# Order of TensorE's work by slack, LayerNorm's channel sums partly on GpSimd, and a fourth convolution buffer

### What does this kernel compute?

```python
def rms_norm(z, g):
    zf = z.astype(jnp.float32)
    zf = zf * lax.rsqrt(jnp.mean(zf * zf, axis=-1, keepdims=True) + NORM_EPS)
    return (zf * g.astype(jnp.float32)).astype(z.dtype)

def conformer_conv(h, w_pw1, w_dw, b_dw, ln_g, ln_b, w_pw2):
    a = h @ w_pw1
    a1, a2 = jnp.split(a, 2, axis=-1)
    g = a1 * jax.nn.sigmoid(a2)
    y = lax.conv_general_dilated(g, w_dw[:, None, :], ...) + b_dw   # depthwise, width 31
    yf = y.astype(jnp.float32)
    mu = jnp.mean(yf, axis=-1, keepdims=True)
    var = jnp.mean(jnp.square(yf - mu), axis=-1, keepdims=True)
    yf = (yf - mu) * lax.rsqrt(var + NORM_EPS) * ln_g + ln_b
    y = (yf * jax.nn.sigmoid(yf)).astype(h.dtype)
    return y @ w_pw2

for l in range(DEPTH):          # 4
    # even l: pooling and windowed attention;  odd l: conformer_conv
    x = x + g1 * mixer(modulate(rms_norm(x), sh1, sc1))
    x = x + g2 * sq_relu_mlp(modulate(rms_norm(x), sh2, sc2), w1[l], w2[l])
return rms_norm(x, final_g)
```

### What was edited?

The S matmuls run for chunks 3 and 7 only. GpSimd adds chunks 0 to 3, and then 4 to 7, of the convolution's output (ya) and of its squares (qa) in pieces of H's own memory for that tile, so they wait for that tile's last A matmul; By on VectorE is gone, and the two banks are taken from chunk 3 on. Three of the norms (the first two of the program and the last) are summed by eight matmuls straight from bf16 squares, without GpSimd. The scratch reload has four buffers (NG) in place of three. In the Plan, TensorE first looks, in the same priorities, only at units whose inputs have been there for a stated slack (SLACK: 6.0 us for modulation, 2.5 for B, 1.0 for st, 0.3 to 0.5 otherwise), and takes any ready unit if there is none; some modelled durations are longer. The clause on scarce banks compares with SCARCE = -1, a count that no set of free banks has. The order of the units changes on every engine with the Plan.

```diff
+def by_ones(l, nrm, ti):
+
+    return (l, nrm, ti) in ((0, 0, CTX), (0, 0, 0), (DEPTH, 0, 3))
...
-        s["S"].append(("S",) + x)
+        if x[2] % 4 == 3:
+            s["S"].append(("S",) + x)
...
-        pool["ad"] += [("ad",) + n + (k,) for k in range(6)]
+        if not by_ones(*n):
+            pool["ad"] += [("ad",) + n + (k,) for k in range(6)]
...
-        dve["By"].append(("By",) + x)
+        if x[2] % 4:
+            pool["ya"].append(("ya",) + x)
+            pool["qa"].append(("qa",) + x)
...
+BQ_AFTER = {2: 1, 3: 2, 4: 3, 5: 3, 6: 5, 7: 6}
+NG = 4
...
-            out.append(("POOL", ("ad",) + u[1:] + (5,)))
+            out.append(("ACT", ("sq",) + u[1:] + (7,)) if by_ones(*u[1:]) else ("POOL", ("ad",) + u[1:] + (5,)))
...
-            out += [("DVE", ("By",) + u[1:]), ("ACT", ("Bq",) + u[1:])]
+            out += [("POOL", ("ya",) + u[1:]), ("POOL", ("qa",) + u[1:])]
...
-            out.append(("ACT", ("Bi",) + u[1:]))
+            out += [("ACT", ("Bi",) + u[1:]), ("PE", ("A", l, u[2], 7))]
+            if u[3] in BQ_AFTER:
+                out.append(("POOL", ("qa", l, u[2], BQ_AFTER[u[3]])))
...
+        elif k in ("ya", "qa"):
+            out += [("ACT", ("Bi" if k == "ya" else "Bq",) + u[1:]), ("PE", ("A", l, u[2], 7))]
+            if u[3] == 7:
+                out.append(("PE", ("S", l, u[2], 3)))
...
-    if k == "rp" or (k in ("pv", "S") and u[3] > 0):
+    if k == "rp" or (k == "pv" and u[3] > 0) or (k == "S" and u[3] == 7):
...
-      "POOL": {"nm": 1.31, "ad": 1.31, "load": 0.85, "consts": 3.0, "taps": 1.7},
+      "DVE": {"s1": 0.7, "s2": 0.75, "mod": 0.17, "ab": 0.5, "nm": 0.85, "fo": 0.88, "K": 1.4, "Q": 1.4, "rp": 0.7, "U": 0.7, "bd": 0.7, "mk": 0.74,
+              "dn": 0.7, "fi": 0.7, "O": 0.75, "A": 0.7, "w4": 1.25, "lnv": 2.1, "lnp": 1.4, "C": 0.75},
+      "POOL": {"nm": 1.31, "ad": 1.4, "ya": 1.4, "qa": 1.4, "load": 0.85, "consts": 3.0, "taps": 1.7},
...
-DMA = {"x": 8.4, "pwf": 1.1, "rope": 2.1, "zero": 1.0, "A": 0.6, "ld": 2.3, "fo": 2.1, "load": 7.2, "consts": 3.0, "taps": 0.9}
-LANDS = 1.6
...
+DMA = {"x": 8.4, "pwf": 1.1, "rope": 2.1, "zero": 1.0, "A": 0.6, "ld": 2.3, "fo": 2.1, "load": 7.0, "consts": 3.0, "taps": 0.9}
+LANDS = {"SP": 1.6, "POOL": 2.8}
...
+SCARCE = -1
+SLACK = {"mod": 6.0, "B": 2.5, "st": 1.0, "proj": 0.5, "sc": 0.3, "pv": 0.4, "rp": 0.3}
...
+    if u[0] == "st" and eng == "PE" and by_ones(*u[1:]):
+        us = 1.8
...
-                for k, q in heads[e].items():
+
+                for k, q, slack in [(k, q, True) for k, q in heads[e].items() if e == "PE"] + [(k, q, False) for k, q in heads[e].items()]:
                     if not q:
                         continue
                     u = q[0]
                     t = ready(e, u)
                     if t is None:
+                        continue
+                    if slack and t + SLACK.get(k, 0.5) > now:
                         continue
...
+                    if len(free_banks) <= SCARCE and any(g[0] == "bank" for g in gives.get((e, u), ())):
+                        key -= 3.0
...
-    G4 = [ac("g4_%d" % i, [128, 4, 540], BF16) for i in range(3)]
-    YBF = [ac("ybf%d" % i, [128, 512], BF16) for i in range(2)]
-    YSQ = [ac("ysq%d" % i, [128, 512], BF16) for i in range(2)]
+    G4 = [ac("g4_%d" % i, [128, 4, 540], BF16) for i in range(NG)]
...
+                    if by_ones(l, nrm, ti):
+                        e.wait_ge(act["sq"], NTH[("sq", l, nrm, ti, 7)])
+                        for c in range(8):
+                            mm = e.matmul(ps[0][:, 0:n], ONES[:, :], H[:, c, t0:t0 + n], start=c == 0, stop=c == 7)
+                    else:
+                        e.wait_ge(pool_ad, NTH[("ad", l, nrm, ti, 5)])
+                        for c in (6, 7):
+                            mm = e.matmul(ps[0][:, 0:n], ONES[:, :], H[:, c, t0:t0 + n], start=c == 6, stop=c == 7)
...
-                    q3 = dwk(u) % 3
-                    e.wait_ge(g_in[q3], 64 * (dwk(u) // 3 + 1))
+                    q3, q4 = dwk(u) % 3, dwk(u) % NG
+                    e.wait_ge(g_in[q4], 64 * (dwk(u) // NG + 1))
...
-                    b0, b1 = [PS[x] for x in PLAN.bank[("S", l, si, 0)]]
-                    e.wait_ge(dve["By"], dwk(u) + 1)
-                    e.matmul(b0[:, 0:n], ONES[:, :], YBF[dwk(u) % 2][:, 0:n], start=c == 0, stop=c == 7)
-                    e.wait_ge(act["Bq"], dwk(u) + 1)
-                    e.matmul(b1[:, 0:n], ONES[:, :], YSQ[dwk(u) % 2][:, 0:n], start=c == 0, stop=c == 7).then_inc(pe["S"], 1)
+                    b0, b1 = [PS[x] for x in PLAN.bank[("S", l, si, 3)]]
+                    e.wait_ge(pool_ya, NTH[("ya",) + u[1:]])
+                    e.matmul(b0[:, 0:n], ONES[:, :], H[:, 6, t0:t0 + n], start=c == 3, stop=c == 7)
+                    e.wait_ge(pool_qa, NTH[("qa",) + u[1:]])
+                    e.matmul(b1[:, 0:n], ONES[:, :], H[:, 7, t0:t0 + n], start=c == 3, stop=c == 7).then_inc(pe["S"], 1)
...
+                    if by_ones(l, nrm, ti):
+                        e.activation(H[:, c, t0:t0 + n], X[:, c, t0:t0 + n], AF.Square).then_inc(act["sq"], 1)
+                        continue
...
-                    m = dwk(u)
-                    e.wait_ge(act["Bi"], m + 1)
-                    if m >= 2:
-                        e.wait_ge(pe["S"], m - 1)
-                    e.activation(YSQ[m % 2][:, 0:n], YB[:, c, 0:n], AF.Square).then_inc(act["Bq"], 1)
+                    e.wait_ge(act["Bi"], dwk(u) + 1)
+                    if c == 0:
+
+                        e.wait_ge(pe["A"], NTH[("A", l, si, 7)])
+                    if c in BQ_AFTER:
+                        e.wait_ge(pool_qa, NTH[("qa", l, si, BQ_AFTER[c])])
+                    e.activation(piece(1 if c % 4 == 0 else 2, tiles_of(l)[si]), YB[:, c, 0:n].rearrange("p (a b) -> p a b", a=2), AF.Square).then_inc(act["Bq"], 1)
...
-                elif k == "By":
-                    l, si, c = u[1:]
-                    t0, n, s = span(tiles_of(l)[si])
-                    m = dwk(u)
-                    e.wait_ge(act["Bi"], m + 1)
-                    if m >= 2:
-                        e.wait_ge(pe["S"], m - 1)
-                    e.tensor_copy(YBF[m % 2][:, 0:n], YB[:, c, 0:n]).then_inc(dve["By"], 1)
...
+                elif k in ("ya", "qa"):
+                    l, si, c = u[1:]
+                    ti = tiles_of(l)[si]
+                    t0, n, s = span(ti)
+                    done = pool_ya if k == "ya" else pool_qa
+                    halves = lambda x: YB[:, x, 0:n].rearrange("p (a b) -> p a b", a=2)
+                    total = 0 if k == "ya" else 1
+                    first = halves(c - 1) if k == "ya" and c % 4 == 1 else piece(total, ti)
+                    second = halves(c) if k == "ya" else piece(2, ti)
+                    out = piece(total, ti) if c % 4 < 3 else H[:, 6 + total, t0:t0 + n].rearrange("p (a b) -> p a b", a=2)
+                    if k == "ya":
+                        e.wait_ge(act["Bi"], dwk(u) + 1)
+                    else:
+                        e.wait_ge(act["Bq"], dwk(u) + 1)
+                    if c == 1:
+                        e.wait_ge(pe["A"], NTH[("A", l, si, 7)])
+                    if c == 7:
+                        e.wait_ge(pe["S"], NTH[("S", l, si, 3)])
+                    if NTH[u] > 1:
+                        e.wait_ge(done, NTH[u] - 1)
+                    e.tensor_tensor(out, first, second, ALU.add).then_inc(done, 1)
...
-                    if m >= 3:
-                        e.wait_ge(pe["B"], m - 2)
+                    if m >= NG:
+                        e.wait_ge(pe["B"], m - NG + 1)
...
```

More of the change, by code:

```diff
@@ L266, in sided @@
     act = {k: [] for k in ("head", "s1", "sq", "st", "nm", "sc", "rc", "V", "fold", "Ag", "Bi", "Bq", "lnm", "lnr", "lnp")}
-    dve = {k: [] for k in ("s1", "s2", "mod", "ab", "nm", "fo", "K", "Q", "rp", "U", "bd", "mk", "dn", "fi", "O", "A", "w4", "By", "lnv", "lnp", "C")}
-    pool = {k: [] for k in ("consts", "taps", "ad", "nm")}
+    dve = {k: [] for k in ("s1", "s2", "mod", "ab", "nm", "fo", "K", "Q", "rp", "U", "bd", "mk", "dn", "fi", "O", "A", "w4", "lnv", "lnp", "C")}
+    pool = {k: [] for k in ("consts", "taps", "ad", "ya", "qa", "nm")}
     sp = {k: [] for k in ("x", "pwf", "rope", "zero", "A", "ld", "fo")}
@@ L430, in needs @@
             out.append(resid(*u[1:]))
-            if u[4] in SQ_AFTER:
+            if u[4] in SQ_AFTER and not by_ones(*u[1:4]):
                 out.append(("POOL", ("ad",) + u[1:4] + (SQ_AFTER[u[4]],)))
@@ L515, in needs @@
             out.append(("ACT", ("lnr",) + u[1:3]))
-        if k == "By" and dwk(u) >= 2:
-            out.append(("PE", ("S",) + CONV[dwk(u) - 2]))
     elif eng == "POOL":
@@ L527, in needs @@
         elif k == "taps":
-            out.append(("PE", ("sc", 0, 0, 0)))
+            out.append(("SP", ("zero",)))
     elif eng == "SP":
@@ L544, in needs @@
             out += [("SP", ("A", l, right(l, u[2]), u[3])), ("SP", ("zero",))]
-            if dwk(u) >= 3:
```

(46 more changed lines are left out.)

### Where does the old version spend its time?

How to read it: one execution, slowest core, us unless ns; L and a number is a source line. 1 busy time by engine, 2 the same in 40 slices (tenths; PEclk the granted TensorE clock), 3 DMA queues, 4 the chain that set the end, 5 groups by cost and what they waited for, 6 DMA issues and landing times.

```text
span 3173.7 us, 53165 instructions; the slowest of 8 cores (3156.9 to 3173.7 us)
## 1 busy us (share of the span) xinstructions
PE 2964.4 (93%) x17914; PEld 1381.2 (44%) x17914; DVE 2002.5 (63%) x2992; ACT 1199.1 (38%) x1906; POOL 454.1 (14%) x412
## 2 busy tenths in 40 slices
PE   2889999999999889999999889999999989999996
PEld 1333455544543444454454333444444434444442
DVE  1746765666664768566668657655666557866667
ACT  3636621111554655111117547211116555511113
POOL 2302200000220303100004003100003011200004
PEclk9989999999999999999999999999999999999998
DMA  9680177311224676841131120575122476133112
GB/s 171 118 118 16 28 107 111 49 27 27 55 55 118 95 140 94 121 76 27 27 54 21 21 47 1 93 117 84 27 40 38 112 137 126 14 54 54 27 27 106
DMA packets 210979, 220.84 MB, mean 70 GB/s; under 512 B 13088, under 2 KB 183584, under 8 KB 210720
## 3 DMA queue, kind: packets, MB, share of 16 engines
q0 software_dynamic: 143136, 147.97, 31.6%
q1 hardware_dynamic: 67584, 69.47, 8.4%
HBM read 347.96 MB, written 17.40 MB: 115 GB/s over the span
## 4 chain that ended last, share of the span: by engine, by line
PE 72%; DMA 11%; DVE 6%; issue 4%; ACT 3%; POOL 2%; SPq 1%; DVEq 0%; ACTq 0%; POOLq 0%
PE ps L1004 26%; PE ps L996 25%; DMA wr<-w_mod 6%; PE ps L1123 4%; PE ps L1114 3%; PE ps L1133 2%; PE ps L1150 2%; DMA g<-gscratch 2%; DMA gscratch<-gst 2%; PE ps L1025 2%; PE ps L1046 2%; DVE TMP L1339 1%; POOL HF L1497 1%; PE ps L1082 1%; PE ps L1009 1%
## 5 line engine op out<-in xcount | busy, mean ns | idle before, releaser
L1004 PE MATMUL ps<-hid,wr 128*128 128x512 bf16 (+1 forms) x4608 | 983.1, 370 | 17.4 <-DVE hid L1298 15.7
L996 PE MATMUL ps<-H,wr 128*128 128x512 bf16 (+1 forms) x4608 | 969.4, 367 | 2.7 <-DVE X L1304 1.3
L1304 DVE SCALAR_TENSOR_TENSOR X<-ps,MODV,X 128x512 f32<-128x512 f32 (+1 forms) x1152 | 799.0, 717 | 108.1 <-PE ps L1004 50.4
L1175 ACT ACTIVATE RB<-ps 128x512 f32<-128x512 f32 (+1 forms) x576 | 329.1, 572 | 1315.9 <-PE ps L996 1294.1
L1298 DVE TENSOR_TENSOR hid<-RB 128x512 bf16<-128x512 f32 (+1 forms) x576 | 400.3, 698 | 534.1 <-ACT RB L1175 528.7
L1004 PEld LDWEIGHTS ps<-hid,wr 128*128 128x128 bf16 x4608 | 448.8, 98 | 515.0 <-issue 42.8
L996 PEld LDWEIGHTS ps<-H,wr 128*128 128x128 bf16 x4608 | 448.6, 98 | 490.6 <-issue 8.5
L1497 POOL TENSOR_TENSOR HF<-HF 128x512 f32<-128x512 f32 (+1 forms) x164 | 213.7, 1303 | 558.5 <-ACT HF L1182 548.5
L1123 PE MATMUL ps<-H,wr 128*128 128x512 bf16 (+1 forms) x1152 | 245.2, 369 | 2.3 <-ACT H L1209 1.9
L1339 DVE SCALAR_TENSOR_TENSOR TMP<-X,AB,RST 128x512 f32<-128x512 f32 (+1 forms) x296 | 227.9, 803 | 26.2 <-ACT RST L1198 19.9
L1182 ACT ACTIVATE HF<-X 128x512 f32<-128x512 f32 (+1 forms) x328 | 188.1, 598 | 143.0 <-DVE X L1312 45.1
(11 more groups left out here) (99 smaller groups left out, 1825.5 us busy)
## 6 DMA issues: line engine op xcount, KB each, us to landing
wr<-w POOLq DMA_DIRECT2D x64, 1024.0 KB, 10.2
wr<-w_mod POOLq DMA_DIRECT2D x48, 1024.0 KB, 9.0
g<-gscratch SPq DMA_DIRECT2D x256, 135.0 KB, 3.3
wh<-pw POOLq DMA_DIRECT2D x22, 512.0 KB, 6.2
X<-xT SPq DMA_DIRECT2D x4, 2048.0 KB, 11.4
wr<-pw POOLq DMA_DIRECT2D x8, 1024.0 KB, 8.7
gscratch<-gst SPq DMA_DIRECT2D x64, 128.0 KB, 1.8
outT<-outb SPq DMA_DIRECT2D x16, 512.0 KB, 2.9
```

What stands on the lines that cost most here:

```text
L996: mm = e.matmul(ps[0][:, 0:n], w[:, c, hc * 128:(hc + 1) * 128], H[:, c, t0:t0 + n], start=c == 0, stop=c == 7)
L1004: mm = e.matmul(ps[0][:, 0:n], w[:, c, oc * 128:(oc + 1) * 128], HID[i % 2][:, c, 0:n], start=c == 0, stop=c == 3)
L1175: e.activation(RB[r][:, 0:n], PS[PLAN.bank[u][0]][:, 0:n], AF.Relu).then_inc(act["s1"], 1)
L1304: e.scalar_tensor_tensor(x, PS[PLAN.bank[u][0]][:, 0:n], gate(l, 1, oc, s), x, ALU.mult, ALU.add).then_inc(dve["s2"], 1)
```

### How fast was the old version?

| | before |
|---|---|
| median of 3 timed runs | 3185.23 us (lowest 3184.8) |
| the profiled execution, time / span of its slowest core | 3175.18 us / 3173.7 us |
| spans of the eight cores | 3156.9 to 3173.7 us |
| granted TensorE clock, mean by core | 0.978 to 0.982 |
| TensorE matmul busy | 2964.4 us, 93% |
| VectorE busy | 2002.5 us, 63% |
| ScalarE busy | 1199.1 us, 38% |
| GpSimd busy | 454.1 us, 14% |

### What happened to the run time?

New time over old: 0.990, so faster.

The changed kernel takes 3155.26 us against 3186.0 us, a ratio of 0.990 (95% interval 0.988 to 0.992): 31 us faster, in the range that was given, by about half of what was forecast. The slowest core after is core 5, with a span of 3147.8 us.

The account below looks back on a forecast made before the run. The prediction took TensorE, busy 93% of the span, to bound the kernel. It summed -25 (matmuls removed) + 4 (matmuls added) - 37 (waits recovered) = -58 us, from 3185 to about 3127 us, range 3085 to 3165.

Parts of the forecast that it names:

- TensorE bounds the kernel: Whole span: TensorE's matmuls are busy 93%, so only its own work and its waits can move the end.
- 108 fewer matmuls are worth 25 us: LayerNorm's sums on TensorE: 36 of 144 matmuls remain; removal worth between 23 and 41 us, 25 taken.
- The 18 matmuls added for the three direct norms: Norms summed without GpSimd: 4 us added at the dense price, mostly where TensorE idles.
- A third of 117 us of waits, 37 us, is recovered by slack and the fourth buffer: TensorE's waits for modulation slabs (46.6 us), norm sums (37.8) and reload (32.6): MLP matmuls run instead, recovering 37 us.
- the start gained nothing: Start of the kernel: slabs and inputs arrive no sooner, though direct norms shorten the first wait by about two GpSimd additions.
- GpSimd's 108 additions cost nothing unless they hold up weight loads: GpSimd, busy 14% of the span, gains some 140 us over nine tiles, free unless its queue delays weight loads.
- The way to the other side: Serial GpSimd addition chains exposed in nine tiles plus late slabs cost 72 us; with waits unrecovered, ends near 3236 us.

### Why the direction was right and the size was not

**Main cause.** The change is 31 us faster because TensorE's order by slack is worth about 50 us, and moving LayerNorm's sums to GpSimd gives some 22 us of that back. Slack alone took the kernel before to 0.985 of its time (47 us); taking slack out of the changed kernel cost 52 us; keeping everything but the sums on GpSimd gave 0.983 (54 us), against 0.990 for the whole change. Without slack, the rest of the change made the kernel 20 us slower than before.

**The sum.** The forecast added -25 us for matmuls removed, +4 for those added and -37 for waits recovered. The runs give about -15 for the matmuls, -50 for slack, +23 for the additions on GpSimd and +14 that came with moving the sums and was not separated: -28 us, against the 31 measured. The errors had both signs, so that the time still fell inside the range is in part luck.

**TensorE bounds the kernel.** Right: 93% busy before and after. But its busy time at a given amount of work is not fixed, and the forecast had counted a wait only at its own length. With slack alone added to the kernel before, the same 17914 matmuls of core 5 were busy 17.9 us less, at a mean granted clock (the share of the full clock) of 0.985 in place of 0.981, while idle time fell by 9.6 us. The six cores whose traces hold every matmul (the other two lack some 300) show the same: 8 to 23 us less busy, 3.5 to 20 us less idle, each at a higher mean clock. With slack taken out of the changed kernel, core 5 was busy 26 us longer, at 0.969 in place of 0.981, and idle 24 us longer; it is the extreme, since three other cores were busy 0, 16 and 18 us longer. The core with 16 us had nearly the same mean clock in both (0.976 and 0.975), so the clock is not shown to be all of it.

**108 fewer matmuls are worth 25 us.** Mis-sized: 15 us. With the 144 matmuls back in the changed order, those 108 were busy 21.5 us on core 5, 0.20 us each, near the 0.213 us of a dense line. But about 9 us of that fell into waits (12 us on core 5), which the forecast did not subtract. The 18 matmuls added for the three direct norms were priced at 4 us; the norm sums of core 5 went from 25.0 to 31.2 us busy, 6 us more.

**A third of 117 us of waits, 37 us, is recovered by slack and the fourth buffer.** The recovery came, but it is not where the gain lies. With slack alone, the three waits (modulation slabs, norm sums, reload) fell on core 5 from 116.9 to 78.9 us, 38 us, as forecast; waits on other lines grew by 29 us, among them those of attention for ScalarE and of the MLP for VectorE's residual update, so that idle time fell by 10 us only. The larger part of what the traces show, 18 us, is shorter busy time, which the forecast had not counted. In the whole change the three waits fell to 29.0 + 16.2 + 3.7 + 45.7 = 95 us, only 22 us less than before: the wait for the reload, which slack alone cut from 39.6 to 17.3 us, rose to 45.7. The fourth buffer has no part in it that can be seen: with three buffers the ratio was 0.991 against 0.990. As the forecast said, the start gained nothing: on core 5 the first wait for a norm sum fell from 15.5 to 12.9 us, that for slabs in the first 70 us rose from 24.7 to 29.0 us, and the first attention scores began at 67.9 us in place of 67.3.

**GpSimd's 108 additions cost nothing unless they hold up weight loads.** This is the step that failed. They cost 23 us, and not through weight loads: the wait for those of the second pointwise convolution fell from 6.2 to 3.0 us on core 5, and after the first 70 us none for a modulation slab is left. With each addition cut to 16 columns of each half, so that most of the sum is left out, in the same order and with the same TensorE work, the kernel took 0.983 of the time before in place of 0.990. On core 5 VectorE's busy time fell by 35 us with that, and TensorE's idle time by 24 us (by 6 to 24 us on the six cores whose traces hold every matmul). So the additions take back more than the 15 us that the removed matmuls give. The 72 casts taken off VectorE, 32 us of its time before, bought nothing: VectorE ended 24 us busier. Slack alone, with the casts still there, had made it 16 us busier. The forecast looked at GpSimd's share of the span, 14%, and not at the convolution stages, where that engine went from 68 to 150 us busy in 380.

GpSimd at work slows VectorE's instructions that read two tensors of SBUF. The Trainium skill says so in the page "GPSIMD Engine Reference", section 8, Key points: GpSimd shares its SBUF interfaces with VectorE, with contention against VectorE instructions that have two SBUF inputs. The trace agrees: LayerNorm's multiplication, with two SBUF inputs, went from a mean of 714 ns before to 895 ns after, with 813 ns for slack alone and 756 ns with the additions cut short, and the residual update, with one operand in PSUM, stayed at 747 ns.

**The way to the other side**, a serial chain of additions exposed in each tile and late weight loads, ending near 3236 us, was half seen: TensorE's idle time in the two convolution stages is 94 us with the sums on GpSimd and 52 us without, and without slack the change did end slower, by 20 us. But the loads were not late, and with slack the gain outweighed it.

**What stays open.** Undoing the additions (23 us) and putting the matmuls back (15 us) would together give 8 us, and undoing the move of the sums as a whole gave 22 us. The 14 us between were not separated: the move also changes the units' order, the time for which two banks are held, and what ScalarE's squares wait for, and the matmuls put back ran in a row and not in pairs. Nor did a run tell how much of the 23 us comes through slower VectorE instructions and how much through the length of the chain of additions; TensorE's own wait for a sum from GpSimd was 0.8 us on core 5, so most of it reached TensorE through other engines. How slack shortens TensorE's busy time, and where the half of slack's 47 us lies that the traces do not show, is open too. Which entries of the slack table matter was not tried.

### What carries over to other kernels?

Work taken off the bounding engine is worth its time less what it had filled of that engine's waits (15 us of 22 us busy here); ask whether it sat in a stage that waits anyway. Before moving work to an idle engine, look at that engine and its neighbour in the stage where the work lands, not over the span, and at which operands the neighbour reads: additions on an engine 14% busy cost 23 us here. Where a static order comes from a model, demanding that inputs have been ready for a while before high-priority work is taken can be worth more than removing work (about 50 us against 15 here), and it should be measured alone, since a combined change hides a part that loses.

### What did the runs show of the hardware?

The contention is by whole instructions. Minimum, median and longest of LayerNorm's multiplication on VectorE, core 5, before and then after:

```profile
L1466 DVE TENSOR_TENSOR yb<-yb,var x72: 424/692/1103, 913.1 to 2693.7; 128x512 f32<-128x512 f32 x64, 128x256 f32<-128x256 f32 x8
```

```profile
L1488 DVE TENSOR_TENSOR yb<-yb,var x72: 424/692/2381, 908.5 to 2689.4; 128x512 f32<-128x512 f32 x64, 128x256 f32<-128x256 f32 x8
```

The median stays at 692 ns: most are untouched. On core 5, 15 of the 72 took over 720 ns after the change, against 4 before. Each of the 15 overlaps a GpSimd addition and ends 0.55 to 0.56 us after that addition does, where an undisturbed one takes 0.69 us in all. Ten of them, of 1566 to 1721 ns, overlap one of the new additions, such as this one:

```profile
987.07 1.72 POOL L1541 TENSOR_TENSOR HF<-HF 128x512 f32<-128x512 f32 x1
```

```profile
987.76 1.58 DVE L1488 TENSOR_TENSOR yb<-yb,var 128x512 f32<-128x512 f32 x1
```

The addition ends at 988.79 us and the multiplication at 989.34. The other five overlap an addition for the norms, which the kernel before had too; the longest, 2381 ns, is among them and is there with the additions cut short as well, so it is not due to the new ones. The page "SBUF — State Buffer" of the Trainium skill, section "SBUF: two separate sides", describes the pair of SBUF ports that VectorE and GpSimd share as an exclusive lock held for the whole instruction; the trace agrees, by these durations.
